# The first mixer's gated norm: squares added on VectorE, their sum over partitions in two rounded products

### Which function is being tuned?

```python
def ssd_mixer(u, w_in, conv_w, conv_b, dt_bias, a_log, d_skip, norm_w, w_out):
    ...
    y = y_diag + y_off + d_skip.astype(jnp.float32).reshape(g_, r_)[:, :, None] * xs
    y = y.reshape(bsz, seq, SSD_D_INNER) * jax.nn.silu(z.astype(jnp.float32))
    y = rms_norm(y.reshape(bsz, seq, g_, SSD_D_INNER // g_), norm_w.reshape(g_, SSD_D_INNER // g_))
    y = y.reshape(bsz, seq, SSD_D_INNER).astype(u.dtype)
    return y @ w_out
```

### What does the change do?

The four squares of a group are now added to one tile, the first two on GpSimd as before, the third and fourth on VectorE (`square_summed`). ScalarE rounds the sum to fp32r (`ys_hi`), VectorE subtracts (`ys_lo`, in the place of `xdtd`'s second half), and `y_sq` is two fp32r products with a broadcast column of ones, 11 slices into the next group. The gating of the fourth tile goes from GpSimd to VectorE (`y_gated`). In groups 0 to 2 the low parts of two of the four tiles of normed `y` go from GpSimd to VectorE (`y_lo`). The order on VectorE is: last `y_tile`, gating, last addition, the convolution of `c` 5, the subtraction, `y_norm`. Two slices move from behind the transposes of `xs` to ahead of them.

```diff
+        ones_c = sb("ones_c", [P, 1], F32R)
+        ones_r = ones_c[:].broadcast_to([P, P])
...
+        ys_hi = sb("ys_hi", [P, T], F32R, over_rs0)
...
+        ys_lo = sb("ys_lo", [P, T], F32R, over_xdtd)
...
             def ssd_lo(g):
-                for j in range(4):
+                b_at.add(2 if g + 1 < GROUPS else 0)
+                for j in range(2 if g + 1 < GROUPS else 4):
...
                 if g:
-                    gated(g - 1, 3)
                     ssd_lo(g - 1)
-                    pool.wait_ge(yvar_done, g * 3)
+                    pool.wait_ge(yvar_done, g)
...
-            gated(GROUPS - 1, 3)
...
+            nc.scalar.activation(ones_c[:], ones[:, 0:1], ACT.Copy).then_inc(pick_ready, 1)
...
-                slot = j if j < 2 else 3 - j
-                nc.scalar.activation(xdtd[:, slot], xs2[g % 2][:, j], ACT.Square).then_inc(ysq_ready, 1)
+                if j >= 2:
+                    act.wait_ge(ysum_ready, g * 4 + j - 1)
+                nc.scalar.activation(xdtd[:, min(j, 1)], xs2[g % 2][:, j], ACT.Square).then_inc(ysq_ready, 1)
+                if j == 3:
+                    act.wait_ge(ysum_ready, g * 4 + 3)
+                    act.wait_ge(yvar_done, g)
+                    nc.scalar.activation(ys_hi[:], xdtd[:, 0], ACT.Copy).then_inc(ysq_ready, 1)
...
+            def y_gated(g):
+
+                dve.wait_ge(y_ready, g * 4 + 3)
+                dve.wait_ge(yv_ready, g * 4 + 4)
+                nc.vector.tensor_tensor(xs2[g % 2][:, 3], xs2[g % 2][:, 3], zt[:, 3], ALU.mult).then_inc(y_ready, 1)
+
+            def square_summed(g, j):
+
+                dve.wait_ge(ysq_ready, g * 5 + j + 1)
+                dve.wait_ge(ysum_ready, g * 4 + j - 1)
+                nc.vector.tensor_tensor(xdtd[:, 0], xdtd[:, 0], xdtd[:, 1], ALU.add).then_inc(ysum_ready, 1)
+
+            def square_low(g):
+
+                dve.wait_ge(ysq_ready, g * 5 + 5)
+                dve.wait_ge(ysum_ready, g * 4 + 3)
+                nc.vector.tensor_tensor(ys_lo[:], xdtd[:, 0], ys_hi[:].bitcast(F32), ALU.subtract).then_inc(ysum_ready, 1)
...
+            def y_lo(g):
+
+                for j in range(2, 4):
+                    dve.wait_ge(bhi_ready, 4 * g + j + 1)
+                    dve.wait_ge(blo_ready, 4 * g + j)
+                    nc.vector.tensor_tensor(b_lo[:, 4 * (g % 2) + j, 0:T], xs2[g % 2][:, j],
+                                            b_hi[:, 4 * (g % 2) + j, 0:T].bitcast(F32), ALU.subtract).then_inc(blo_ready, 1)
...
                 if g:
                     y_tile(g - 1, 3)
+                    y_gated(g - 1)
+                    square_summed(g - 1, 3)
                     convolved(g, 5, bank[SSD_TILES.index(("c", g, 5)) % 2])
+                    square_low(g - 1)
                     y_norm(g - 1)
...
+                if g:
+                    y_lo(g - 1)
...
+                square_summed(g, 2)
             y_tile(GROUPS - 1, 3)
-            ssd_evict("end", 0)
+            y_gated(GROUPS - 1)
+            ssd_evict("end", 0, which=slice(0, 1))
+            square_summed(GROUPS - 1, 3)
+            square_low(GROUPS - 1)
+            ssd_evict("end", 0, which=slice(1, None))
...
-            def y_sq(g, j):
-                if j == 1:
-                    pe.wait_ge(ysum_ready, g + 1)
-                    pe.wait_ge(yn_ready, 4 * g)
-                else:
-                    pe.wait_ge(ysq_ready, g * 4 + (j + 1))
-                nc.tensor.matmul(bank[2], ones, xdtd[:, 1 if j == 2 else 0], start=(j == 1), stop=(j == 3)).then_inc(yvar_done, 1)
+            def y_sq(g):
+                pe.wait_ge(ysum_ready, g * 4 + 4)
+                pe.wait_ge(yn_ready, 4 * g)
+                nc.tensor.matmul(bank[2], ones_r, ys_hi[:], start=True, stop=False)
+                nc.tensor.matmul(bank[2], ones_r, ys_lo[:], start=False, stop=True).then_inc(yvar_done, 1)
...
                 pour("a", g, 0)
+                pour("a", g, 1)
+                for _ in range(3):
+                    next(ssd_stream)
                 if g:
-                    y_sq(g - 1, 2)
-                pour("a", g, 1)
-                if g:
-                    y_sq(g - 1, 3)
-                pour("a", g, 2)
+                    y_sq(g - 1)
+                for _ in range(SSD_PLAN["a", g, 2][0] - 3 + (2 if g else 0)):
+                    next(ssd_stream)
...
-                pour("a", g, 3)
+                for _ in range(SSD_PLAN["a", g, 3][0] - (2 if g else 0)):
+                    next(ssd_stream)
...
-                    if j == 3:
-                        y_sq(g, 1)
...
             pour("end", 0)
-            y_sq(GROUPS - 1, 2)
-            y_sq(GROUPS - 1, 3)
+            y_sq(GROUPS - 1)
             pour("end", 1)
```

More of the change, by code:

```diff
@@ L265, in two_blocks @@
         cst = sb("cst", [P, T], F32R)
+        over_rs0 = ExitStack()
+        ys_hi = sb("ys_hi", [P, T], F32R, over_rs0)
+        over_rs0.close()
         rs0 = sb("rs0", [P, L2])
@@ L281, in two_blocks @@
         xdt = sb("xdt", [P, NCH, T], F32, ssd)
+        over_xdtd = ExitStack()
+        sb("under_ys_lo", [P, T], F32, over_xdtd)
+        ys_lo = sb("ys_lo", [P, T], F32R, over_xdtd)
+        over_xdtd.close()
         xdtd = sb("xdtd", [P, 2, T], F32, ssd)
@@ L2049, in ssd_lo @@
             def ssd_lo(g):
-                for j in range(4):
+                b_at.add(2 if g + 1 < GROUPS else 0)
+                for j in range(2 if g + 1 < GROUPS else 4):
                     b = 4 * (g % 2) + j
-                    pool.wait_ge(bhi_ready, b_at(1))
+                    pool.wait_ge(bhi_ready, 4 * g + j + 1)
                     nc.gpsimd.tensor_tensor(b_lo[:, b, 0:T], xs2[g % 2][:, j], b_hi[:, b, 0:T].bitcast(F32),
@@ L2057, in y_sum @@
             def y_sum(g):
-                pool.wait_ge(ysq_ready, g * 4 + 2)
+                pool.wait_ge(ysq_ready, g * 5 + 2)
                 nc.gpsimd.tensor_tensor(xdtd[:, 0], xdtd[:, 0], xdtd[:, 1], ALU.add).then_inc(ysum_ready, 1)
@@ L2389, in y_squares @@
                 act.wait_ge(st_done, g * 3 + 3)
[L2390 to L2393, removed]
-                slot = j if j < 2 else 3 - j
-                nc.scalar.activation(xdtd[:, slot], xs2[g % 2][:, j], ACT.Square).then_inc(ysq_ready, 1)
+                if j >= 2:
[5 more added lines that the diff above has]
+                    nc.scalar.activation(ys_hi[:], xdtd[:, 0], ACT.Copy).then_inc(ysq_ready, 1)
             def y_rstd(g):
-                act.wait_ge(yvar_done, g * 3 + 3)
+                act.wait_ge(yvar_done, g + 1)
                 own.did(nc.scalar.activation(eh[0], bank[2], ACT.Ln, scale=1.0 / 512, bias=lneps[:, 0:1]))
@@ L3206, in _ @@
             pe.wait_ge(dts_ready, 1)
-            pe.wait_ge(pick_ready, 6)
+            pe.wait_ge(pick_ready, 7)
             for c in range(NCH):
```

### Where does the old version spend its time?

The page is one execution under the profiler, slowest core; times in us unless marked ns, Lnnn a source line. Parts: engine busy times, 40 slices in busy tenths (PEclk is TensorE's granted clock), DMA queues, the critical chain, the costliest instruction groups (busy, mean ns, idle before and its releaser), DMA issues.

```text
span 2282.2 us, 31346 instructions
## 1 busy us (share of the span) xinstructions
PE 2233.9 (98%) x12303; PEld 1824.5 (80%) x12303; DVE 928.5 (41%) x1521; ACT 878.1 (38%) x1253; POOL 1220.8 (53%) x1058
## 2 busy tenths in 40 slices
PE   8999999999999999999999999999999999999998
PEld 6777777788888777777778888877888889889897
DVE  5556554611111632666551111157554236414233
ACT  4343343624224454555362423435333224222223
POOL 3665666645454465888765444445313245555555
PEclk9999999999999999999999999999999999999999
DMA  5222212232222222211232233222311113333232
GB/s 158 74 63 86 74 62 85 77 102 92 92 92 93 92 89 68 66 56 56 66 103 92 92 97 104 90 95 71 100 48 38 56 56 93 93 93 93 92 97 79
DMA packets 236567, 189.68 MB, mean 83 GB/s; under 512 B 9295, under 2 KB 225804, under 8 KB 236316
## 3 DMA queue, kind: packets, MB, share of 16 engines
q1 hardware_dynamic: 234190, 183.78, 26.2%
q10 hardware_dynamic: 2254, 4.18, 0.6%
HBM read 185.83 MB, written 2.10 MB: 82 GB/s over the span
## 4 chain that ended last, share of the span: by engine, by line
PE 88%; POOL 4%; DVE 3%; ACT 3%; issue 2%; DMA 0%; SPq 0%; DVEq 0%; ACTq 0%; POOLq 0%
PE ps L2908 44%; PE ps L3181 12%; PE ps L1470 8%; PE ps L679 4%; PE ps L3047 3%; PE ps L2950 3%; PE ps L2960 2%; POOL hdd L460 2%; POOL hdd L458 2%; PE ps L1821 1%; PE ps L1571 1%; POOL w_lo L1976 1%; PE ps L747 1%; PE ps L3314 1%; DVE xc L2593 1%
## 5 line engine op out<-in xcount | busy, mean ns | idle before, releaser
L1976 POOL TENSOR_TENSOR w_lo<-raw,w_hi 128x512 fp32r<-128x512 f32 (+2 forms) x756 | 909.5, 1236 | 907.6 <-ACT w_hi L2154 891.2
L2154 ACT ACTIVATE w_hi<-raw 128x2048 fp32r<-128x2048 f32 (+2 forms) x187 | 324.7, 1737 | 525.4 <-PE ps L2908 348.6
L2908 PE MATMUL ps<-b_hi,w_hi 128*128 128x512 f32 (+1 forms) x1080 | 360.9, 360 | 2.0 <-POOL w_lo L1976 2.0
L2908 PE MATMUL ps<-b_hi,w_lo 128*128 128x512 f32 (+1 forms) x1080 | 361.8, 360 | 0.0
L2908 PE MATMUL ps<-b_lo,w_hi 128*128 128x512 f32 (+1 forms) x1080 | 360.3, 359 | 0.0
L2908 PEld LDWEIGHTS ps<-b_hi,w_hi 128*128 128x128 f32 x1080 | 193.0, 188 | 36.8 <-POOL w_lo L1976 2.5
L2908 PEld LDWEIGHTS ps<-b_hi,w_lo 128*128 128x128 f32 x1080 | 191.7, 188 | 32.3 <-issue 0.5
L2908 PEld LDWEIGHTS ps<-b_lo,w_hi 128*128 128x128 f32 x1080 | 192.0, 188 | 31.6
L2908 PE MATMUL ps<-a_hi,w_lo 128*128 128x512 f32 x512 | 202.5, 396 | 0.0
L2908 PE MATMUL ps<-a_lo,w_hi 128*128 128x512 f32 x512 | 201.3, 393 | 0.0
L2908 PE MATMUL ps<-a_hi,w_hi 128*128 128x512 f32 x512 | 201.1, 393 | 0.0
(11 more groups left out here) (436 smaller groups left out, 4295.6 us busy)
## 6 DMA issues: line engine op xcount, KB each, us to landing
raw<-in_mlp_w_dram SPq DMA_DIRECT2D x128, 512.0 KB, 4.3
raw<-in_w_up_dram SPq DMA_DIRECT2D x44, 512.0 KB, 5.0
raw<-in_ssd_w_in_dram SPq DMA_DIRECT2D x40, 512.0 KB, 4.8
raw<-in_hgrn_w_in_dram SPq DMA_DIRECT2D x48, 256.0 KB, 3.2
raw<-in_w_in_dram SPq DMA_DIRECT2D x24, 512.0 KB, 5.2
raw<-in_w_down_dram SPq DMA_DIRECT2D x20, 512.0 KB, 3.9
raw<-in_ssd_w_out_dram SPq DMA_DIRECT2D x16, 512.0 KB, 4.2
raw<-in_ple_w_gate_dram SPq DMA_DIRECT2D x12, 512.0 KB, 4.0
```

What stands on the lines that cost most here:

```text
L1976: last = nc.gpsimd.tensor_tensor(w_lo[:, slot, piece], raw[:, slot, i * q:(i + 1) * q], w_hi[:, slot, piece].bitcast(F32), ALU.subtract)
L2154: nc.scalar.activation(w_hi[:, slot, at:at + n], raw[:, slot, 0:n], ACT.Copy).then_inc(whi_ready, 1)
L2908: last = nc.tensor.matmul(ps[:, b + s, 0:nn], w[:, k, m * P:(m + 1) * P], v[:, k, c0 + s * nn:c0 + (s + 1) * nn], start=(k == 0 and first) ...
```

### What were the times without the change?

| what | value |
|---|---|
| time, median of 3 runs | 2284.87 us (2283.62 to 2288.29) |
| profiled execution: its own time | 2283.97 us |
| profiled execution: span | 2282.2 us |
| TensorE busy | 2233.9 us, 98% of the span |
| GpSimd busy | 1220.8 us, 53% |
| VectorE busy | 928.5 us, 41% |
| ScalarE busy | 878.1 us, 38% |
| granted TensorE clock, all 40 slices of the span | 90% of full speed or more |
| TensorE's share of the chain that ended last | 88% |
| products of `y_sq` (L3226): instructions, duration | 24, 592 ns median |

### Did it help?

Change in run time: +0.62%.

| | before | after |
|---|---|---|
| time, median | 2285.45 us (4 runs) | 2299.75 us (4 runs, 2299.28 to 2300.39) |
| ratio to before | | 1.0062, 95% interval 1.0050 to 1.0074 |
| profiled execution: its own time | 2283.97 us | 2300.14 us |
| profiled execution: span | 2282.2 us | 2298.1 us |
| TensorE busy | 2233.9 us | 2240.6 us |

The kernel became slower by 14.3 us. The last two lines are distances of starts in the timeline of TensorE and hold one turn of groups, or the last group's end, each. A turn became 3.3, 3.4 and 3.2 us longer, and the end 1.0 us shorter: 8.9 us of the loss lie in the first mixer, where the change acts.

What follows compares the result with a forecast made beforehand. TensorE was taken to set the pace where the change acts: about 2.4 us a group saved, 9.6 us over four groups, less 1 to 3 us given back to waits, gave 2277.3 us, range 2274 to 2282 us.

Steps and rivals of the forecast that it cites:

- That two fp32r products for the sum of squares cost about 0.5 us in place of 2.9 us on TensorE: TensorE's chain: two fp32r products replace three fp32 products of 2.94 us a group, taking about 2.4 us a group off.
- That the sum would be ready about when TensorE has done 11 slices, with 0 to 0.5 us of waiting: VectorE and ScalarE: nine or so steps, 6.8 us and handovers, against 7.6 us of slices; near a tie, 0 to 0.5 us waiting.
- That the transposes might wait 0 to 0.5 us for the activated xs: Transposes come about 1 us earlier; activated xs were ready some 0.7 us ahead of them; 0 to 0.5 us of waiting.
- That the sum would be done a little earlier than before: Sum of squares ahead of the transposes: done a little earlier, helping keep their wait to 0 to 0.5 us.
- The strongest way to a slower kernel: VectorE handovers and ScalarE activations make TensorE wait 3.5 us or more a turn: about 2290 us; slower had chance 0.04.
- That 0.5 us of the last group's gain would be lost to GpSimd's low parts: Behind the last group, output products wait for GpSimd's cut and four low parts, 10.1 us; perhaps 0.5 us of gain lost.

### Why was the prediction wrong?

The prediction was 2277.3 us, faster; the kernel took 2299.75 us, slower by 14.3 us.

The main cause is the order in which the change puts its work. With the convolution put back ahead of the last addition, and the two slices behind the transposes, and all else as changed, the kernel took 2288.1 us, 11.6 us less. TensorE stood 3.3 us a turn for the work that now came late, and ran slower behind these waits. The second cause is the new tile of one column: it displaces nearly all tiles behind it by 32 bytes, and with it alone the unchanged kernel went from 2285.5 to 2291.4 us, 3.8 us of it between runs at the same granted clock. With both orders put back and the column 64 bytes wide the loss was gone: 2284.9 us, ratio to before 0.9997 (0.9988 to 1.0007).

Point by point:

- *That two fp32r products for the sum of squares cost about 0.5 us in place of 2.9 us on TensorE* was right: they start 0.23 us apart, 0.47 us in all.
- *That the sum would be ready about when TensorE has done 11 slices, with 0 to 0.5 us of waiting*, is the first step that failed. The chain was added up to the two products, and the convolution in its midst was taken as mere time. But the convolution reads a bank of PSUM that the stream of projection products writes again at its ninth slice, before the two products. With the gating and the addition ahead of it, it ended 7.0 us behind the end of the last product of `y` at the second turn, and TensorE stood 1.3 us a turn. With the convolution put first this wait was gone, and the kernel took 2293.1 us, 6.6 us less. The sum itself was about in time, as the prediction had it: with the convolution put first the two products waited some 0.2 us for it (they start 0.44 to 0.46 us behind the product ahead of them, where 0.24 us is usual), behind the stall not at all.
- *That the transposes might wait 0 to 0.5 us for the activated xs* is the second. It looked at the wrong consumer. The two slices moved ahead of the transposes open the third `z` tile, whose bank the first `z` tile must leave, and ScalarE activates that one behind the four tiles of `xs`. TensorE stood 2.0 us a turn for it, and then the transposes had no wait. With the slices put back, the kernel took 2292.1 us, 7.7 us less; but without the two slices ahead of them the transposes waited for `xs`, 1.2 us a turn.
- *That the sum would be done a little earlier than before* failed too. The first step on ScalarE that needs it started 10.2 us behind the start of the last product of `y` in each turn, against 8.8 us before the change, and 9.0 us with both orders put back. So what TensorE saved could not shorten the path over ScalarE to `xs`: with both orders put back a turn was only 0.4 to 0.6 us shorter than before the change, though 2.5 us of products had left it.
- The clock was not thought of. Behind the two stalls TensorE got 0.79 of its clock over 8 us, and the 16 transposes took 2.95 us in the chain in place of 1.75. With the convolution put first, a turn with such a stretch measured 87.8 us and one without 86.3 us, so 1.5 us each, and the changed kernel had one in every turn. With the convolution first one of the three was left, with the slices put back none. So both single steps, 6.6 and 7.7 us, count the same stretches, and sum to more than the 11.6 us of both. The Trainium skill, page "TensorE: Matmul & The Clock Gate", section "Part 1: The HAM clock gate", says that a busy array gets 2.4 GHz and an idle one falls back to 1.2 GHz; the traces agree, with the lower level seen in each of the changed kernel's turns and in none of those turns before the change.
- *The strongest way to a slower kernel* was named rightly in kind, TensorE waiting 3.5 us or more a turn, and priced at about 2290 us; slower had a chance of only 0.04. The waits measured 1.3 and 2.0 us by the trace; with the lower clock behind them a turn was 3.2 to 3.4 us longer although 2.5 us of products had left it.
- *That 0.5 us of the last group's gain would be lost to GpSimd's low parts* was right in kind: the wait was 0.4 us. The end became 1.0 us shorter, not some 2 us; the remaining 1 us was not split further.
- That a tile of one column costs anything was not in the sum at all. It cost 5.8 us in the kernel before, 3.8 us between runs at the same granted clock; 5.1 us came back when it was made 64 bytes wide in the changed kernel, a part of it by the clock, and 3.2 us with both orders put back. The Trainium skill, page "SBUF — State Buffer", section "Operand start alignment", tells only where an operand may start, and says of itself that it is "about legality, not speed"; these runs show a speed that depends on the place.

Some of the loss between the mixer and the end lies in stretches at the lower clock around later layer norms, which came out longer or shorter from kernel to kernel and from run to run: the unchanged kernel alone took 2283.0 to 2288.6 us in 28 runs, the shorter the higher its granted clock on average. What makes the clock fall there was not tested.

### What carries over to other kernels?

When work is put ahead of an operation, list all that waits for that operation's end, above all the buffers that it gives back, and find the first consumer in the order of the engine that sets the pace: here it was a PSUM bank's next writer, three slices ahead of the consumer that the sum was made for. When fill work is moved, ask what its own buffers wait for. And a tile that is allotted in the midst of others is a change to all that lie behind it: put it at the end, or measure it alone.

### What did the runs show of the hardware that was not expected?

- fp32r products of 128x512 started 231.6 ns apart with the tiles where they were, 232.3 ns apart with most of them 32 bytes further on, and 231.6 ns apart with them 64 bytes further on (430 to 780 us of each kernel). That is 0.3% of a product, and 3 to 4 us of the kernel between runs at the same granted clock (2291.1 against 2287.3 us with the column alone, 2288.2 against 2284.8 us with both orders put back). Why, and why the last stage did not recover with 64 bytes, is open.
- Behind two short waits, of 1.3 and 2.0 us some 8 us apart, TensorE fell to the lower of its two clock levels in five of the six turns that had both (granted clock 0.79 over 8 us at the turn shown); with the 2.0 us wait alone it fell in one turn of three, and with the 1.3 us wait and transposes that waited 1.2 us in pieces in none of three. One such stretch cost about 1.5 us.
- VectorE's gating of one tile, whose operands all lie in SBUF, took 1.34 us at the turn shown, while GpSimd cut a chunk of weights in SBUF at the same time; that cut took 5.95 us, against 5.03 us at the same turn before the change. Alone, a VectorE addition of that size took 0.69 us. The Trainium skill, page "SBUF — State Buffer", section "Who interferes with whom", says that a VectorE instruction with two inputs in SBUF contends with a GpSimd instruction that reads SBUF; the trace agrees in that both operations grew.
